# The running sum of a 31 tap convolution in a PSUM bank, taps read from their product's bank, and all low halves of activation tiles on VectorE

**Trace summary.** One profiled execution on the slowest core, in us unless ns is written; L12 is line 12 of the kernel. 1 busy time (PEld: TensorE's weight loads), 2 busy tenths in 40 slices (PEclk: granted clock), 3 DMA queues, 4 the chain that ended last, 5 costly groups with the idle time before them and its releaser, 6 DMA issues.

```text
span 4241.1 us, 40126 instructions
## 1 busy us (share of the span) xinstructions
PE 3680.0 (87%) x15604; PEld 2845.8 (67%) x15604; DVE 2070.5 (49%) x2625; ACT 1456.4 (34%) x1815; POOL 686.5 (16%) x328
## 2 busy tenths in 40 slices
PE   7998868889999787557998789997898888698998
PEld 6886656666888565434676578884686666586886
DVE  7556699734333446543333333333416666534433
ACT  2323216433222444434221222223435445323222
POOL 4000322241000343110221100002232221000000
PEclk9999989899999998767899899998999999898999
DMA  7553212122232111001011223221121111131322
GB/s 283 187 185 99 75 48 71 62 78 75 95 100 90 50 65 40 29 22 35 30 45 45 65 75 99 95 95 61 60 91 54 50 50 50 41 98 65 100 95 75
DMA packets 94110, 331.52 MB, mean 78 GB/s; under 512 B 10448, under 2 KB 11600, under 8 KB 93664
## 3 DMA queue, kind: packets, MB, share of 16 engines
q1 hardware_dynamic: 92336, 325.68, 23.3%
q10 hardware_dynamic: 1584, 3.28, 0.2%
HBM read 326.82 MB, written 2.10 MB: 78 GB/s over the span
## 4 chain that ended last, share of the span: by engine, by line
PE 68%; DVE 22%; ACT 7%; issue 2%; POOL 0%; DMA 0%; ACTq 0%; DVEq 0%; SPq 0%; POOLq 0%
PE bank L371 16%; PE bank L372 16%; PE bank L373 16%; DVE work L1894 7%; PE bank L416 3%; PE bank L440 2%; PE bank L441 2%; PE bank L442 2%; PE bank L375 2%; PE bank L782 2%; DVE scratch L1798 2%; DVE work L2464 1%; DVE work L1891 1%; DVE work L1825 1%; DVE work L1798 1%
## 5 line engine op out<-in xcount | busy, mean ns | idle before, releaser
L371 PE MATMUL bank<-work_split,weight_ring_high 128*128 128x512 f32 x3664 | 1506.9, 411 | 145.1 <-POOL weight_ring_low L1695 63.8
L372 PE MATMUL bank<-work_split,weight_ring_high 128*128 128x512 f32 x3664 | 1456.0, 397 | 0.0
L373 PE MATMUL bank<-work_split,weight_ring_low 128*128 128x512 f32 x3664 | 1453.5, 397 | 0.0
L371 PEld LDWEIGHTS bank<-work_split,weight_ring_high 128*128 128x128 f32 x3664 | 707.7, 193 | 358.4 <-issue 113.1
L1695 POOL TENSOR_TENSOR weight_ring_low<-weight_ring,weight_ring_high 128x1024 fp32r<-128x1024 f32 x220 | 540.1, 2455 | 2418.7 <-ACT weight_ring_high L1046 1671.4
L372 PEld LDWEIGHTS bank<-work_split,weight_ring_high 128*128 128x128 f32 x3664 | 708.1, 193 | 156.0 <-issue 15.4
L373 PEld LDWEIGHTS bank<-work_split,weight_ring_low 128*128 128x128 f32 x3664 | 705.5, 193 | 152.7
L1046 ACT ACTIVATE weight_ring_high<-weight_ring 128x1024 fp32r<-128x1024 f32 (+1 forms) x528 | 554.7, 1051 | 703.6 <-PE bank L373 487.2
L1695 DVE TENSOR_TENSOR weight_ring_low<-weight_ring,weight_ring_high 128x1024 fp32r<-128x1024 f32 (+1 forms) x308 | 371.8, 1207 | 413.2 <-ACT weight_ring_high L1046 407.9
L1894 DVE SCALAR_TENSOR_TENSOR work<-work,vector_columns 128x511 f32<-128x511 f32 (+7 forms) x264 | 248.7, 942 | 9.3
L440 PE MATMUL bank<-work_split,weight_ring_high 128*128 128x512 f32 x448 | 183.0, 409 | 63.0 <-DVE work_split L1783 37.1
(11 more groups left out here) (334 smaller groups left out, 3515.9 us busy)
## 6 DMA issues: line engine op xcount, KB each, us to landing
weight_ring<-weights SPq DMA_DIRECT2D x504, 512.0 KB, 3.3
work<-ada_w_T SPq DMA_DIRECT2D x72, 512.0 KB, 4.2
weight_ring<-weights SPq DMA_DIRECT2D x24, 384.0 KB, 3.0
weight_ring<-weights SPq DMA_DIRECT2D x24, 256.0 KB, 2.6
work<-x SPq DMA_DIRECT2D x4, 512.0 KB, 11.7
work<-rel_rows ACTq DMA_DIRECT2D x8, 256.0 KB, 2.7
out<-work SPq DMA_DIRECT2D x1, 2048.0 KB, 6.2
constant_columns<-constants SPq DMA_DIRECT2D x1, 1408.0 KB, 8.7
```

The source lines that it names most:

```text
L371: e.matmul(bank, pair(w[0], at), x, start=first, stop=False)
L372: e.matmul(bank, pair(w[0], at), x_low, start=False, stop=False)
L373: last = e.matmul(bank, pair(w[1], at), x, start=False, stop=end)
```

**Starting point.**

| what | value |
|---|---|
| device time, median of 3 runs | 4246.57 us (4245.96 to 4246.78) |
| device time of the profiled execution | 4242.92 us |
| its span in the profile | 4241.1 us |
| TensorE busy | 3680.0 us (87%) |
| VectorE (DVE) busy | 2070.5 us (49%) |
| ScalarE (ACT) busy | 1456.4 us (34%) |
| GpSimd (POOL) busy | 686.5 us (16%) |
| chain that ended last: PE, DVE, ACT | 68%, 22%, 7% |
| of that chain, DVE at L1894, the taps | 7% |

**Reference program.**

```python
u = modulate(x, sh2, sc2)
proj = u @ w_in
xr, gr, conf_in, gate_a, gate_b = jnp.split(proj, IN_SPLITS, axis=-1)

xr = causal_depthwise_conv(xr, rnn_conv_w, rnn_conv_b)        # 4 taps
hr = rg_lru(xr, rglru_w_r, rglru_b_r, rglru_w_i, rglru_b_i, rglru_lambda)
ya = (hr * jax.nn.gelu(gr)) @ rnn_w_proj

glu = conf_in[..., :D_CONV] * jax.nn.sigmoid(conf_in[..., D_CONV:])
hb = causal_depthwise_conv(glu, conf_dw_w, conf_dw_b)         # 31 taps
hb = jax.nn.silu(layer_norm(hb, conf_ln_g, conf_ln_b))
yb = hb @ conf_w_proj
merged = jax.nn.sigmoid(gate_a) * ya + jax.nn.sigmoid(gate_b) * yb
out = merged @ mix_w_out
```

**Patch.** The 31 tap convolution's running sum is kept in a PSUM bank in place of the SBUF tile it ends in; the last tap, and a copy of the first 30 columns, move it to SBUF. That bank is one of the "mat" ring. The recurrence's gate products get a ring of the three others. The 4 tap convolution reads the product `xr` in its bank, so ScalarE's eight copies of it are gone. GpSimd makes no low halves of activation tiles any more; VectorE makes all eight of each stage. The calls of `split_low` and of its relatives in GpSimd's program are removed in all blocks (left out below, as are the calls that lose an argument).

```diff
+        self.rings = dict(RINGS, rg=())
...
     def low_ready(self, k, *name):
-        return (self.GP if k % 2 else self.VE).at(*name, k)
+        return self.VE.at(*name, k)
...
+        self.conv_bank = self.occupant.index(("glu_gate", 2))
+        self.occupant[self.conv_bank] = ("conv",)
+        self.rings["rg"] = [i for i in range(4, 8) if i != self.conv_bank]
...
-            e.matmul(self.pe_take(e, "mat", "rg_r", k), pair(w, 0), self.t(40 + k), start=True, stop=True).then_inc(
+            e.matmul(self.pe_take(e, "rg", "rg_r", k), pair(w, 0), self.t(40 + k), start=True, stop=True).then_inc(
...
-            e.matmul(self.pe_take(e, "mat", "rg_i", k), pair(w, 1), self.t(40 + k), start=True, stop=True).then_inc(
+            e.matmul(self.pe_take(e, "rg", "rg_i", k), pair(w, 1), self.t(40 + k), start=True, stop=True).then_inc(
...
         for k in range(KD):
             self.act_highs(e, "xr", k)
-            e.wait_ge(*PE.at("xr", k))
-            e.wait_ge(*(VE.at("xc", k - 2) if k >= 2 else VE.at("glu", KD - 1)))
-            AC.after(e).activation(S[k % 2], self.bank("xr", k), ACT.Copy).then_inc(
-                AC.sem, AC.mark("xr", k, frees=("xr", k)))
...
-    def split_low_tile(self, e, steps, st, first, high, k, name="u"):
-        if k % 2 == (steps is self.GP):
...
+    def split_low_tile(self, e, st, first, high, k, name="u"):
+        e.wait_ge(*self.AC.at(st, "u_high", k))
+        self.VE.after(e).tensor_tensor(self.r(first + k), self.t(first + k), self.r(high + k), ALU.subtract).then_inc(
+            self.VE.sem, self.VE.mark(st, name, k))
...
+    def dve_taps_in_bank(self, e, k, x, out):
+        AC, VE, bank, n = self.AC, self.VE, self.banks[self.conv_bank], CONF_TAPS
+        w = lambda back: self.v("conf_dw_w", (n - 1 - back) * 8 + k)
+        if k == 0:
+            e.wait_ge(*AC.at("glu_gate", 2))
+        VE.after(e).tensor_scalar(bank, x, w(0), self.v("conf_dw_b", k), ALU.mult, ALU.add).then_inc(VE.sem, VE.mark())
+        for back in range(1, n - 1):
+            yield
+            VE.after(e).scalar_tensor_tensor(bank[:, back:T], x[:, 0:T - back], w(back), bank[:, back:T], ALU.mult,
+                                             ALU.add).then_inc(VE.sem, VE.mark())
+        yield
+        VE.after(e).tensor_copy(out[:, 0:n - 1], bank[:, 0:n - 1]).then_inc(VE.sem, VE.mark())
+        VE.after(e).scalar_tensor_tensor(out[:, n - 1:T], x[:, 0:T - n + 1], w(n - 1), bank[:, n - 1:T], ALU.mult,
+                                         ALU.add).then_inc(VE.sem, VE.mark("hb", k, frees=("conv",)))
+        yield
...
         for k in range(KD):
             for _ in range(4):
                 next(conv)
-            e.wait_ge(*AC.at("xr", k))
-            drain(self.dve_taps(e, XC(k), S[k % 2], lambda j, k=k: self.v("rnn_conv_w", j * 8 + k),
-                                self.v("rnn_conv_b", k), 4, "xc", k))
+            e.wait_ge(*PE.at("xr", k))
+            drain(self.dve_taps(e, XC(k), self.bank("xr", k), lambda j, k=k: self.v("rnn_conv_w", j * 8 + k),
+                                self.v("rnn_conv_b", k), 4, "xc", k, frees=("xr", k)))
```

More of the change, by code:

```diff
@@ L285, in begin @@
         self.ada_at = []
-        self.turns, self.occupant = dict.fromkeys(RINGS, 0), [None] * 8
+        self.rings = dict(RINGS, rg=())
+        self.turns, self.occupant = dict.fromkeys(self.rings, 0), [None] * 8
         self.next_high, self.next_low, self.ada_turn = 0, {"VE": 0, "GP": 0}, 0
@@ L320, in low_ready @@
     def low_ready(self, k, *name):
-        return (self.GP if k % 2 else self.VE).at(*name, k)
+        return self.VE.at(*name, k)
     def pe_take(self, e, ring, *key):
-        i = RINGS[ring][self.turns[ring] % len(RINGS[ring])]
+        i = self.rings[ring][self.turns[ring] % len(self.rings[ring])]
         self.turns[ring] += 1
@@ L1883, in dve_add_to_x, with dve_taps @@
         return add
-    def dve_taps(self, e, out, x, w, b, n_taps, *name, free=None):
+    def dve_taps(self, e, out, x, w, b, n_taps, *name, frees=None):
         VE = self.VE
@@ L1893, in dve_taps @@
             yield
+            last = back == n_taps - 1
             VE.after(e).scalar_tensor_tensor(out[:, back:T], x[:, 0:T - back], w(n_taps - 1 - back), out[:, back:T],
                                              ALU.mult, ALU.add).then_inc(
-                VE.sem, VE.mark(*(name if back == n_taps - 1 else ())))
+                VE.sem, VE.mark(*(name if last else ()), frees=frees if last else None))
+        yield
[13 more added lines that the diff above has]
+                                         ALU.add).then_inc(VE.sem, VE.mark("hb", k, frees=("conv",)))
         yield
@@ L1905, in dve_block1 @@
             self.dve_modulated_tile(e, "ffn1", 0, k, (self.loaded[f"x{k // 2}"], 16))
-            self.split_low_tile(e, VE, "ffn1", 8, 40, k)
+            self.split_low_tile(e, "ffn1", 8, 40, k)
         rate, neg_rate = self.small[:, 8:16], self.small[:, 16:24]
@@ L1922, in dve_block1 @@
         drain(rest)
-        self.dve_layer_norm(e, "ffn1", pre, t, None, lambda k: self.split_low_tile(e, VE, "mix1", 8, 16, k))
+        self.dve_layer_norm(e, "ffn1", pre, t, None, lambda k: self.split_low_tile(e, "mix1", 8, 16, k))
         self.dve_mixer1(e)
@@ L1946, in conf_conv @@
             for k in range(KD):
-                yield from self.dve_taps(e, HB(k), GLU(k), lambda j, k=k: self.v("conf_dw_w", j * 8 + k),
-                                         self.v("conf_dw_b", k), CONF_TAPS, "hb", k)
+                yield from self.dve_taps_in_bank(e, k, GLU(k), HB(k))
         conv = conf_conv()
@@ L1989, in dve_mixer1 @@
         scale_by("ya", 0, GA)
-        self.dve_layer_norm(e, "conf", HB, low=lambda k: self.split_low_tile(e, VE, "conf", 32, 24, k, "hb"))
+        self.dve_layer_norm(e, "conf", HB, low=lambda k: self.split_low_tile(e, "conf", 32, 24, k, "hb"))
         for f in range(1, KD):
@@ L2000, in dve_mixer1 @@
             add(f, ("mix1_out", f))
-        self.dve_layer_norm(e, "mix1", GR, t, "ffn2", lambda k: self.split_low_tile(e, VE, "ffn2", 8, 40, k))
+        self.dve_layer_norm(e, "mix1", GR, t, "ffn2", lambda k: self.split_low_tile(e, "ffn2", 8, 40, k))
     def dve_recurrence(self, e):
@@ L2029, in dve_block2 @@
         self.dve_meet(e, "met0")
-        self.dve_rms_norm(e, "rms2", t, U, "mix_norm_g_2", "um2", low=lambda k: self.split_low2(e, VE, k))
+        self.dve_rms_norm(e, "rms2", t, U, "mix_norm_g_2", "um2", low=lambda k: self.split_low2(e, k))
         drain(self.dve_gdn_rows(e))
@@ L2055, in dve_block2 @@
         self.dve_rms_norm(e, "out2", t, U, "ffn_norm_g_2", "ffn3", "in", first="ffn3",
-                          low=lambda k: self.split_low_tile(e, VE, "ffn3", 8, 40, k))
+                          low=lambda k: self.split_low_tile(e, "ffn3", 8, 40, k))
         self.first_lows(e, VE, "ffn3")
@@ L2343, in dve_block3 @@
         self.dve_meet(e, "met4")
-        self.dve_rms_norm(e, "rms3", t, lambda k: t(8 + k), "norm_mix_g_3", "um3", low=lambda k: self.split_low3(e, VE, k))
+        self.dve_rms_norm(e, "rms3", t, lambda k: t(8 + k), "norm_mix_g_3", "um3", low=lambda k: self.split_low3(e, k))
         drain(self.dve_ssd_rates(e))
@@ L2373, in dve_block3 @@
         self.dve_rms_norm(e, "out3", t, lambda k: t(8 + k), "norm_mlp_g_3", "mlp", "in", first="mlp",
-                          low=lambda k: self.split_low_tile(e, VE, "mlp", 8, 40, k))
+                          low=lambda k: self.split_low_tile(e, "mlp", 8, 40, k))
         self.first_lows(e, VE, "mlp")
@@ L2377, in dve_block3, with split_low2, split_low3 @@
         self.dve_rms_norm(e, "mlp", t, lambda k: t(8 + k), "norm_final_g_3", "final")
-    def split_low2(self, e, steps, k):
+    def split_low2(self, e, k):
         e.wait_ge(*self.PE.at("narrow2", k))
-        self.split_low_tile(e, steps, "blk2", 8, 73, k)
-    def split_low3(self, e, steps, k):
+        self.split_low_tile(e, "blk2", 8, 73, k)
+    def split_low3(self, e, k):
         e.wait_ge(*self.PE.at("dt_raw", k))
-        self.split_low_tile(e, steps, "blk3", 8, 16, k)
+        self.split_low_tile(e, "blk3", 8, 16, k)
     def dve_ssd_rates(self, e):
@@ L2593, in pool_block2 @@
         self.lows(e, self.GP, "blk2", "first", 0)
-        for k in range(KD):
-            self.split_low2(e, self.GP, k)
         self.first_lows(e, self.GP, "blk2")
@@ L2675, in gpsimd_program @@
         for k in range(KD):
-            self.split_low_tile(e, GP, "ffn1", 8, 40, k)
             self.lows(e, GP, "ffn1", "first", k)
@@ L2679, in gpsimd_program @@
         self.lows(e, GP, "mix1", "first", 0)
-        self.split_low(e, GP, "mix1", 8, 16)
         self.first_lows(e, GP, "mix1")
         self.lows(e, GP, "ya", 0)
-        self.split_low(e, GP, "conf", 32, 24, "hb")
         self.lows(e, GP, "ya", KD - 1)
@@ L2687, in gpsimd_program @@
         self.lows(e, GP, "yb", KD - 1)
-        self.split_low(e, GP, "ffn2", 8, 40)
```

(4 more changed lines are left out.)

**Estimate beforehand.** The prediction took VectorE to bound the mixer from about 467 to 748 us, its chain of waits running through the taps. Savings of 38 + 10 - 2 = 46 us gave 4200 us, between 4184 and 4224.

**Outcome.** The edit saved 0.99% of the run time.

The kernel after takes 4204.01 us (4201.75 to 4207.04, 4 runs) against 4246.26 us (4245.78 to 4246.78, 4 runs): ratio 0.9901, 95% interval 0.9884 to 0.9918, or 42 us less. The profiled execution took 4201.75 us, with a span of 4199.9 us; the span of before was 41.2 us longer.

The account below looks back on a forecast made before the run.

Parts of the forecast that it names:

- The main cause: Mixer's taps: reading two SBUF inputs, some wait 2.0 us for GpSimd's weight subtraction of 2.46 us; a PSUM sum prevents it.
- That row: Profile row of an operation with one PSUM input: mean 0.687 us over 72 instances, read as never having waited.
- The taps' share: Long-convolution taps on the chain up to 748 us: 19 stalls of 2.0 us go, 38 us off.
- The recurrence's share: Recurrence steps on the chain up to 748 us: hit at random, half of 10 stalls of 2.0 us go, 10 us.
- The costs: Long convolution: the eight copies of 30 columns to SBUF cost some 2 us.
- the 14 us: Taps before 748 us: if also writing PSUM costs 0.06 us more each, 226 taps give back 14 us.
- strongest way to the other side: PSUM taps take 1.05 us, 0.29 us more each, giving back 66 us and ending at 4266 us; slower had chance 0.04.
- ScalarE's copies: Eight copies of `xr` ahead of the 4 tap convolution: off the path, no gain counted.
- the low halves: Activation tiles' low halves, four more per stage on VectorE at 0.70 us: matter little, 0 to 3 us.
- the recurrence's ring of three banks: Recurrence's gate products: it shortens TensorE's lead by half a tile of the recurrence, which should not bind.

**Why the prediction was right, and which terms were off.**

The forecast was 4200 us, 4184 to 4224 us; 4204.0 us was measured, beside 4246.3 us before.

**The main cause was right.** It held that taps reading two SBUF tiles wait for GpSimd's subtractions of weights, and that a running sum in PSUM ends that. Before, the median tap took 0.74 us and those that met a subtraction up to 2.9 us. In all that was some 54 us of VectorE's time up to 800 us (27 of 240 taps, 2.0 us each), 30 us of it before 640 us. After, the 232 taps that keep their sum in PSUM lie between 0.725 and 0.756 us, though 67 of them started while GpSimd subtracted. With nothing but the sum put back into SBUF, the kernel took 4241.2 us, ratio 0.9997 (0.9988 to 1.0006) to before: this one part carries the gain. With GpSimd's subtractions for `w_in` cut from 1024 to 8 columns, which leaves out its low halves, it took 4177.7 us with the sum in SBUF and 4178.6 us with it in PSUM: without GpSimd's work the place of the sum is worth nothing. With the sum in SBUF but the taps' input copied to PSUM it took 4211.8 us and no tap was over 0.752 us: what matters for a tap is how many inputs come from SBUF, and neither the place of the sum nor that of the output.

The Trainium skill states this in "SBUF — State Buffer", section "Who interferes with whom": a VectorE instruction with two SBUF inputs contends with a GpSimd instruction that reads SBUF, the later one blocks until the first is done, and one with a single SBUF input doesn't, outside certain fast modes. By that rule all these runs come out as they did. The trace bears out the exception too: a tile's first operation, a multiply-add of one tensor with constants, has a single SBUF input and took 0.546 us from SBUF to SBUF, but 2.45 and 2.50 us the two times that it started while GpSimd subtracted. From SBUF to PSUM it took 0.814 us and never more, with three of eight started so. So the change ended these stalls as well.

The forecast also read an operation with one input in PSUM, 0.687 us in the mean of 72, as one that never waited. That row couldn't show it, since none of the 72 overlaps with any work of GpSimd; the conclusion was right, but the row didn't support it.

**The taps' share was about right.** 19 stalls of 2.0 us, 38 us, were to come off the chain (one of the 19 is by the trace the first operation of a tile, at 498.63 us). Up to the end of the last scan of before 19 taps and 2 first operations were stalled, 42 us in all, and none of them is after. From the first tap to the end of the last scan the program became 34.3 us shorter (36.2 us with what was saved ahead of the first tap), and the mean sums behind it start 35.3 us earlier. The 42 us less the 5.7 us of costs and 0.8 us more of stalls in the recurrence (both below) would be 35 us.

**The recurrence's share was wrong.** Its stalls, 20 us, were to be halved, since its operations on SBUF tiles would be hit at random. They weren't halved. It has five operations that read SBUF twice; the fifth (0.692 us) started during no subtraction in either kernel and was never delayed. The other four in the kernel before (mean ns of one behind the comma):

```profile
L2018 DVE TENSOR_TENSOR_SCAN work<-scratch 128x512 f32<-128x512 f32 x8 | 18.0, 2250 | 0.3
L2013 DVE TENSOR_TENSOR scratch<-scratch 128x512 f32<-128x512 f32 x8 | 13.7, 1711 | 0.8
L2010 DVE TENSOR_TENSOR scratch<-scratch,work 128x512 f32<-128x512 f32 x8 | 9.5, 1190 | 0.8
L2014 DVE SCALAR_TENSOR_TENSOR scratch<-scratch 128x512 f32<-128x512 f32 x8 | 7.7, 960 | 0.3
```

and after:

```profile
L2030 DVE TENSOR_TENSOR_SCAN work<-scratch 128x512 f32<-128x512 f32 x8 | 18.0, 2244 | 0.3
L2025 DVE TENSOR_TENSOR scratch<-scratch 128x512 f32<-128x512 f32 x8 | 16.5, 2068 | 0.8
L2026 DVE SCALAR_TENSOR_TENSOR scratch<-scratch 128x512 f32<-128x512 f32 x8 | 9.7, 1219 | 0.3
...
L2022 DVE TENSOR_TENSOR scratch<-scratch,work 128x512 f32<-128x512 f32 x8 | 5.5, 692 | 0.8
```

Undisturbed, they take 1.224 us (the scan) and 0.692 us. So the stalls are 48.9 - 26.4 = 22.5 us before (11 of them) and 49.7 - 26.4 = 23.3 us after (13). On the chain 10 of before made 20 us and 8 of after still make 15.6 us. The meetings aren't random but locked in step: both engines follow ScalarE's sequence of recurrence steps and high halves, which itself follows the scan. GpSimd's subtraction at 662.87 us, for one, starts when ScalarE's high half (its copy of the weight unit, which the subtraction needs) has ended at 662.80 us, and ScalarE's next step, at 666.77 us, waited 3.98 us for the scan. In the kernel after, GpSimd starts a subtraction at 610.11, 627.72, 645.26 and 662.87 us, and the scan starts at 610.70, 628.26, 645.87 and 663.44 us, 0.54 to 0.61 us behind it each time. So a scan ends every 17.6 us from 613.98 to 666.70 us, the same period as before (642.96, 660.52 and 678.12 us). In the last four tiles the scan starts 0.4 to 0.7 us ahead of the subtraction and isn't delayed, and a scan ends every 14.6 to 16.8 us. With GpSimd's long subtractions gone it ended every 13.3 to 14.0 us.

**The costs were small, but not as small as forecast.** They were put at 2 us for the copies of 30 columns and came to 5.7 us. A copy takes 0.191 us, 1.5 us for eight. The first operation of a tile of the long convolution went from 0.546 to 0.814 us when it wrote PSUM, and that of the short one from 0.547 to 0.810 us when it read PSUM, 2.1 us for eight of each. A tap that reads and writes PSUM has a median of 740 ns against 739 ns in SBUF: neither the 14 us that the forecast's range kept for it nor its strongest way to the other side, taps of 1.05 us, came. The Trainium skill gives VectorE an overhead of about 60 ns in SBUF and 125 ns in PSUM ("Perfetto Trace Analysis", section "Optimizing Scalar/DVE Operations"); in the taps of this trace no such difference is seen.

**The rest.** ScalarE's copies were off the path, as forecast: with them put back it took 4206.1 us, not separable from 4204.0 us. So were the low halves, nearly: with the odd ones back on GpSimd it took 4205.9 us. That the sum of the forecast, 46 us, came so near the 42 us measured is in part luck: 10 us for the recurrence never came and the costs were 4 us higher, and against that stood two more stalls of the long convolution (4 us), some 2 us ahead of the first tap and some 5 us behind the mixer, none of which was in its sum. What brings those isn't settled: behind the mixer single traces of these variants differ by as much.

From 667 us on the chain in the kernel after no longer runs through the taps, but through ScalarE, GpSimd and TensorE:

```profile
663.44 3.27 DVE work L2030
666.77 1.28 ACT L1237
...
670.24 1.28 ACT L1244
...
673.11 1.07 ACT weight_ring_high L1050
...
674.25 2.35 POOL weight_ring_low L1695
...
676.73 0.77 PE bank L372
```

The two lines of 1.28 us are ScalarE's loads of activation tables. The high half waits its turn behind them, the low half takes GpSimd 2.35 us, and TensorE waits for it. That is the limit there; what its removal would bring by itself wasn't tried, since the runs with short subtractions (4177.7 and 4178.6 us) end the recurrence's stalls together with it. Whether the recurrence's ring of three banks adds to it wasn't tried by itself.

**What to carry to other kernels.**

Where VectorE is the limit and GpSimd works beside it, compare the longest duration of a VectorE group with its median. Long instances that start while a GpSimd instruction runs and end less than their usual duration after it are waits for it. They went away when one of the two SBUF inputs was taken from PSUM, at no price per fp32 tap here: either the accumulator or the operand read again and again. Look at the one-input operations as well: the multiply-add from SBUF to SBUF was stalled too, and with PSUM on one side it wasn't, but took 0.27 us longer each time. Don't count on chance for the operations that are left in SBUF alone: where GpSimd and VectorE both follow a third engine in a loop, they can meet in every round.

**What the runs showed of the hardware that I had not expected.**

- Whether an operation with two SBUF inputs is stalled hangs on when it starts: 24 of 24 short-convolution taps of before took 0.748 to 0.753 us in the same 54 us in which their neighbours took up to 2.74 us, because none of the 24 overlapped with work of GpSimd; all 38 operations with two SBUF inputs that started while it subtracted were stalled.
- One SBUF input is not always enough to be safe: the multiply-add of one SBUF tile with constants, written to SBUF, took 2.45 and 2.50 us in place of 0.546 us in the kernel before, and with ScalarE's copies put back 5 of 8 took 1.04 to 1.39 us.
- The wait runs both ways. GpSimd's subtraction (2.34 us at least, 2.40 us at the median of 46 between 440 and 800 us, in the kernel after) took 2.97 us when it started at 681.72 us, 0.44 us into a scan of 1.22 us.
- The same multiply-add lost its speed when it wrote PSUM (0.546 to 0.814 us) or read it (0.547 to 0.810 us), while the two-input tap kept its own (0.739 and 0.740 us).
